# Two changes in a fused hybrid block: the MoE token gather with one-hot weights and moving residual rows, and the transposed matrix of the triangular inverse made by transposes

### What is the reference?

```python
def step(state, inp):                       # RWKV-7, per token
    r_t, w_t, k_t, v_t, kk_t, a_t = inp
    sa = jnp.einsum('bhvk,bhk->bhv', state, -kk_t)
    state = (state * w_t[:, :, None, :]
             + sa[..., None] * (kk_t * a_t)[:, :, None, :]
             + v_t[..., None] * k_t[:, :, None, :])
    return state, jnp.einsum('bhvk,bhk->bhv', state, r_t)
...
def expert_block(args):                     # tokens of one expert
    tok_b, w_b, e = args
    xb = xf[tok_b]
    hgl = xb @ w1[e] + b1[e]                # w1: 1024 x 2048
    x_glu = jnp.minimum(hgl[:, :D_FF], SWIGLU_LIMIT)
    x_lin = jnp.clip(hgl[:, D_FF:], -SWIGLU_LIMIT, SWIGLU_LIMIT)
    act = (x_lin + 1.0) * (x_glu * jax.nn.sigmoid(SWIGLU_ALPHA * x_glu))
    return (act @ w2[e] + b2[e]) * w_b[:, None]   # w2: 1024 x 1024
out = jnp.zeros_like(xf).at[tok_buf].add(ys.reshape(-1, D))
```

### What was edited?

In the gather the one-hot matrix (128 tokens x 64 slots) becomes PE's weight and the residual rows move through it, 512 columns at a time, into the two halves of bank 6: four products instead of sixteen. The result has token slots on partitions, so ACT copies it to SBUF (XGR) and PE turns it with four transposes; these stand in the middle of W2 (k == 4), and with them the transposes of this item's one-hot, which stood between the scatter and the hidden values' transposes and now go to bank 4. On ACT the copy of XGR comes ahead of the two sigmoids, and a one-element sigmoid opens each item. DVE multiplies the first half of the activations right after its own factors. ACTT takes the place of LIN. In the inverse, levels 0 to 3 make X Y only; DVE adds it to X, PE transposes the new X in 16 transposes, and ACT copies these to X^T.

```diff
@@ -181,7 +181,9 @@
         HS = T34[:, 0:1024]
         TP = T34[:, 1024:2048].rearrange("p (c w) -> p c w", c=KC)
         XG = GQK[:, 0:512].rearrange("p (k s) -> p k s", k=KC)
-        GLU, LIN, SIG, ACTT = (AY[:, 512 * i:512 * (i + 1)].rearrange("p (k s) -> p k s", k=KC) for i in range(4))
+        GLU, LIN, SIG = (AY[:, 512 * i:512 * (i + 1)].rearrange("p (k s) -> p k s", k=KC) for i in range(3))
+        ACTT = LIN
+        XGR = AY[:, 1536:2048]
         YS = YB[:, 0:512]
         B1T = GQK[:, 512:512 + NE * 16].rearrange("p (e c g) -> p e c g", e=NE, g=2)
         GATE = GQK
@@ -247,6 +249,7 @@
             sem("gt_ok"), sem("gtt_ps"), sem("gates_ok"))
         b1_ps, b1_ok = sem("b1_ps"), sem("b1_ok")
         oh_ok, ohg_ok, gathered, xg_ok = sem("oh_ok"), sem("ohg_ok"), sem("gathered"), sem("xg_ok")
+        xgr_ok, xgt_ps = sem("xgr_ok"), sem("xgt_ps")
         h0_ps, w1_used, hs0, hs1 = sem("h0_ps"), sem("w1_used"), sem("hs0"), sem("hs1")
         scattered, ohgt_ps, ohgt_ok, t_ps, t_ok = sem("scattered"), sem("ohgt_ps"), sem("ohgt_ok"), sem("t_ps"), sem("t_ok")
         glu_ok, sig_ok, act_ok, w2_used, ys_ok = sem("glu_ok"), sem("sig_ok"), sem("act_ok"), sem("w2_used"), sem("ys_ok")
@@ -649,6 +652,12 @@
             act.wait_ge(mat_ok, 8)
             act.activation(GSIG, GG, ACT.Sigmoid).then_inc(gsig, 1)
 
+            act.wait_ge(x1t_ok, 8)
+            for lv in range(4):
+                for g in range(4):
+                    act.wait_ge(xx_ps, 8 * lv + 4 + g + 1)
+                    act.activation(XT_[:, 4 * g:4 * g + 4, :], bank(2 * g).rearrange("p (m w) -> p m w", m=4), ACT.Copy).then_inc(x1t_ok, 1)
+
             for g in range(4):
                 act.wait_ge(mv_ps, g + 1)
                 act.activation(AY4[:, g // 2, 4 * (g % 2):4 * (g % 2) + 4, 64:128],
@@ -682,19 +691,24 @@
             act.wait_ge(gtt_ps, 1)
             act.wait_ge(zero_ps, 2)
             act.activation(OHGT[:, :], bank(7)[:, 0:T], ACT.Copy).then_inc(gt_ok, 1)
+            act.wait_ge(gathered, 1)
+            act.activation(XGR, bank(6), ACT.Copy).then_inc(xgr_ok, 1)
             act.wait_ge(cnt_ok, 1)
 
             def item(i):
 
+                act.activation(SM[:, 126:127], SM[:, 100:101], ACT.Sigmoid)
                 act.wait_ge(h0_ps, i + 1)
                 act.activation(HS[:, 0:512].rearrange("p (j q) -> p j q", j=4), bank(4).rearrange("p (q j) -> p j q", j=4),
                                ACT.Copy).then_inc(hs0, 1)
-                act.wait_ge(ohgt_ps, i + 1)
-                act.wait_ge(scattered, i + 1)
-                act.activation(OHGT[:, :], bank(7)[:, 0:T], ACT.Copy).then_inc(ohgt_ok, 1)
+                act.wait_ge(gathered, i + 2)
+                act.activation(XGR, bank(6), ACT.Copy).then_inc(xgr_ok, 1)
                 for g in range(2):
                     act.wait_ge(glu_ok, i * 2 + (g + 1))
                     act.activation(SIG[:, 4 * g:4 * g + 4], GLU[:, 4 * g:4 * g + 4], ACT.Sigmoid, scale=1.702).then_inc(sig_ok, 1)
+                act.wait_ge(ohgt_ps, i + 1)
+                act.wait_ge(scattered, i + 1)
+                act.activation(OHGT[:, :], bank(4)[:, 0:T], ACT.Copy).then_inc(ohgt_ok, 1)
                 act.wait_ge(w2_used, i * W2C + W2C)
                 act.activation(YS, bank(7), ACT.Copy).then_inc(ys_ok, 1)
 
@@ -893,12 +907,13 @@
                 for g in range(4):
                     if lv == 4 and g == 2:
                         gla_state(1)
-                    dve.wait_ge(xx_ps, 4 * lv + g + 1)
+                    dve.wait_ge(xx_ps, 8 * lv + g + 1)
                     if lv < 4:
-                        signal(dve.tensor_tensor(X_[:, 4 * g:4 * g + 4, :], bank(2 * g + 1).rearrange("p (m w) -> p m w", m=4),
-                                                 X_[:, 4 * g:4 * g + 4, :], ALU.add), xx_ok)
-                    link(dve.tensor_tensor(XT_[:, 4 * g:4 * g + 4, :], bank(2 * g).rearrange("p (m w) -> p m w", m=4),
-                                           XT_[:, 4 * g:4 * g + 4, :], ALU.add), xx_ok)
+                        link(dve.tensor_tensor(X_[:, 4 * g:4 * g + 4, :], bank(2 * g + 1).rearrange("p (m w) -> p m w", m=4),
+                                               X_[:, 4 * g:4 * g + 4, :], ALU.add), xx_ok)
+                    else:
+                        link(dve.tensor_tensor(XT_[:, 4 * g:4 * g + 4, :], bank(2 * g).rearrange("p (m w) -> p m w", m=4),
+                                               XT_[:, 4 * g:4 * g + 4, :], ALU.add), xx_ok)
             for g in range(4):
                 dve.wait_ge(wu_ps, g + 1)
                 dve.tensor_copy(WU[:, :, g // 2, 4 * (g % 2):4 * (g % 2) + 4, :].rearrange("p w h d -> p h w d"),
@@ -1039,8 +1054,9 @@
                         ins.then_inc(oh_ok, 1)
 
             def gather_evac():
-                dve.tensor_tensor(XG, bank(6).rearrange("p (k s) -> p k s", k=KC),
-                                  col("norm_ffn", 0, 8).unsqueeze(2).broadcast_to([P, KC, SLOTS]), ALU.mult).then_inc(xg_ok, 1)
+                dve.tensor_tensor(XG.rearrange("p (h q) s -> p q h s", h=2), bank(6).rearrange("p (q h s) -> p q h s", q=4, h=2),
+                                  col("norm_ffn", 0, 8).rearrange("p (h q) -> p q h", h=2).unsqueeze(3).broadcast_to([P, 4, 2, SLOTS]),
+                                  ALU.mult).then_inc(xg_ok, 1)
 
             one_hot(0, 0)
 
@@ -1048,7 +1064,7 @@
             dve.wait_ge(gvg_ok, 4)
             link(dve.tensor_copy(B1T.rearrange("p e c g -> p g c e"), bank(5).rearrange("p (g c e) -> p g c e", g=2, c=8)), b1_ok)
             dve.wait_ge(gtt_ps, 1)
-            dve.wait_ge(gathered, 1)
+            dve.wait_ge(xgt_ps, 1)
             gather_evac()
 
             def item(i, b, e, nb_, ne_):
@@ -1076,12 +1092,10 @@
                     dve.wait_ge(lin_ok, i * 2 + (g + 1))
                     dve.scalar_tensor_tensor(out=LIN[:, cs], in0=LIN[:, cs], scalar=1.0, in1=GLU[:, cs], op0=ALU.add,
                                              op1=ALU.mult).then_inc(gl_ok, 1)
-                for g in range(2):
-                    cs = slice(4 * g, 4 * g + 4)
                     dve.wait_ge(gl_ok, i * 2 + (g + 1))
                     dve.wait_ge(sig_ok, i * 2 + (g + 1))
                     dve.tensor_tensor(ACTT[:, cs], LIN[:, cs], SIG[:, cs], ALU.mult).then_inc(act_ok, 1)
-                dve.wait_ge(gathered, i + 2)
+                dve.wait_ge(xgt_ps, i + 2)
                 gather_evac()
 
             def experts(nb):
@@ -1318,7 +1332,8 @@
                         pe.wait_ge(att_ok, 2)
                         pe.wait_ge(gate_ok, 2)
                     if lv:
-                        pe.wait_ge(xx_ok, 2 * (4 * (lv - 1) + g + 1))
+                        pe.wait_ge(xx_ok, 4 * (lv - 1) + g + 1)
+                        pe.wait_ge(x1t_ok, 8 + 4 * (lv - 1) + g + 1)
                     for q in range(4):
                         ins = mm(bank(2 * g)[:, P * q:P * (q + 1)], MT[:, 4 * g + q, 0:P], X_[:, 4 * g + q, :])
                     ins.then_inc(y_ps, 1)
@@ -1330,16 +1345,22 @@
                         gla_state(1)
                         gla_added(1)
                     pe.wait_ge(y_ok, 4 * lv + g + 1)
-                    if lv < 4:
+                    for q in range(4):
+                        if lv < 4:
+                            ins = mm(bank(2 * g + 1)[:, P * q:P * (q + 1)], XT_[:, 4 * g + q, :], Y_[:, 4 * g + q, :])
+                        else:
+                            ins = mm(bank(2 * g)[:, P * q:P * (q + 1)], Y_[:, 4 * g + q, :], XT_[:, 4 * g + q, :])
+                    ins.then_inc(xx_ps, 1)
+                if lv < 4:
+                    for g in range(4):
+                        pe.wait_ge(xx_ok, 4 * lv + g + 1)
                         for q in range(4):
-                            mm(bank(2 * g + 1)[:, P * q:P * (q + 1)], XT_[:, 4 * g + q, :], Y_[:, 4 * g + q, :])
-                    for q in range(4):
-                        ins = mm(bank(2 * g)[:, P * q:P * (q + 1)], Y_[:, 4 * g + q, :], XT_[:, 4 * g + q, :])
-                    ins.then_inc(xx_ps, 1)
+                            ins = pe.transpose(bank(2 * g)[:, P * q:P * (q + 1)], X_[:, 4 * g + q, :], ID[:, :])
+                        ins.then_inc(xx_ps, 1)
 
             for g in range(4):
                 t = g // 2
-                pe.wait_ge(xx_ok, 2 * 16 + g + 1)
+                pe.wait_ge(xx_ok, 16 + g + 1)
                 for q in range(4):
                     h = 4 * (g % 2) + q
                     ins = mm(bank(2 * g)[:, 64 * q:64 * (q + 1)], MT[:, 4 * g + q, 256:384], Vt[:, 512 * t + 64 * h:512 * t + 64 * (h + 1)])
@@ -1476,11 +1497,18 @@
             open_sums(1)
 
             def gather():
-                for k in range(KC):
-                    for t in range(TT):
-                        ins = mm(bank(6)[:, SLOTS * k:SLOTS * (k + 1)], paired(XB3[:, t, :], k), OH3[:, t, :],
-                                 k == 0 and t == 0, t == 1, True)
+                for t in range(TT):
```

(26 more changed lines are left out.)

### What does the profiler show before the change?

How to read it: one execution, slowest core, us unless ns; L and a number is a source line. 1 busy time by engine, 2 the same in 40 slices (tenths; PEclk the granted TensorE clock), 3 DMA queues, 4 the chain that set the end, 5 groups by cost and what they waited for, 6 DMA issues and landing times.

```text
span 1253.9 us, 15922 instructions
## 1 busy us (share of the span) xinstructions
PE 1197.7 (96%) x6347; PEld 646.7 (52%) x6347; DVE 345.4 (28%) x772; ACT 232.4 (19%) x353; POOL 57.9 (5%) x102
## 2 busy tenths in 40 slices
PE   6999899998999999999999999999999999999996
PEld 5877798653544444445444444444454444444452
DVE  1362775621221111222211111111223111111122
ACT  3233100110211211121111121111121121111123
POOL 7003700000000000000000000000000000000000
PEclk9999999988999999999999999999999999999999
DMA  9501002975999999999999999999999999999950
GB/s 317 178 1 34 26 1 107 371 283 209 413 429 428 430 427 428 429 429 428 428 429 429 428 429 429 429 428 429 429 428 429 429 428 429 429 429 429 429 237 34
DMA packets 41811, 431.99 MB, mean 345 GB/s; under 512 B 5268, under 2 KB 8664, under 8 KB 16664
## 3 DMA queue, kind: packets, MB, share of 16 engines
q1 hardware_dynamic: 41784, 431.63, 82.4%
HBM read 430.57 MB, written 1.05 MB: 344 GB/s over the span
## 4 chain that ended last, share of the span: by engine, by line
PE 72%; DMA 23%; POOL 1%; DVE 1%; issue 1%; ACT 1%; SPq 0%; ACTq 0%; DVEq 0%; POOLq 0%
PE ps L1129 69%; DMA ring<-in_w_dram 23%; PE ps L1533 1%; PE ps L1143 1%; PE ps L1527 1%; POOL ring L509 1%; POOL ring L508 0%; POOL ring L507 0%; DMA xb<-in_x_dram 0%; PE ps L1230 0%; ACT t L531 0%; PE ps L1467 0%; DVE bu L743 0%; DVE xb L752 0%; SPq L305 0%
## 5 line engine op out<-in xcount | busy, mean ns | idle before, releaser
L1129 PE MATMUL ps<-ring,ay 128*64 128x512 f32 x1024 | 229.1, 596 | 13.1 <-DMA ring<-in_w_dram 12.0
L1129 PE MATMUL ps<-ring,gqk 128*64 128x512 f32 x1024 | 224.8, 597 | 8.3 <-issue 5.6
L1063 DVE COPY t<-ps 128x512 f32<-128x512 f32 x32 | 22.1, 691 | 634.8 <-PE ps L1129 634.8
L1129 PEld LDWEIGHTS ps<-ring,gqk 128*64 128x64 f32 x1024 | 80.0, 138 | 150.1 <-issue 145.1
L1129 PEld LDWEIGHTS ps<-ring,ay 128*64 128x64 f32 x1024 | 73.5, 137 | 144.9 <-issue 139.6
L1129 PE MATMUL ps<-oh,xb 128*128 128x64 f32 x1056 | 128.2, 280 | 0.0
L1129 PEld LDWEIGHTS ps<-oh,xb 128*128 128x128 f32 x1056 | 127.4, 197 | 1.0 <-issue 1.0
L690 ACT ACTIVATE t<-ps 128x512 f32<-128x512 f32 x32 | 19.1, 597 | 365.3 <-PE ps L1129 365.3
L1129 PE MATMUL ps<-ring,bu 128*128 128x512 f32 (+1 forms) x224 | 83.8, 533 | 1.1 <-DVE bu L745 1.0
L1129 PE MATMUL ps<-ring 128*128 128x128 f32 (+5 forms) x556 | 70.7, 288 | 1.5 <-POOL ring L509 1.5
L699 ACT ACTIVATE yb<-ps 128x512 f32<-128x512 f32 x32 | 19.1, 597 | 271.0 <-PE ps L1129 271.0
(11 more groups left out here) (288 smaller groups left out, 886.3 us busy)
## 6 DMA issues: line engine op xcount, KB each, us to landing
ring<-in_w_dram SPq DMA_DIRECT2D x128, 2048.0 KB, 22.9
lg<-in_w_dram SPq DMA_DIRECT2D x16, 2048.0 KB, 25.2
ka<-in_w_dram SPq DMA_DIRECT2D x16, 2048.0 KB, 28.3
bu<-in_w_dram SPq DMA_DIRECT2D x16, 2048.0 KB, 28.3
bkv<-in_w_dram SPq DMA_DIRECT2D x16, 2048.0 KB, 30.5
ring<-in_w_in_dram SPq DMA_DIRECT2D x5, 2048.0 KB, 17.4
ring<-in_w_out_dram SPq DMA_DIRECT2D x1, 4096.0 KB, 14.4
ring<-in_w_ple_gate_dram SPq DMA_DIRECT2D x1, 4096.0 KB, 32.7
```

The source lines that it names most:

```text
L1063: dve.tensor_copy(HS[:, 512:1024].rearrange("p (j q) -> p j q", j=4), bank(5).rearrange("p (q j) -> p j q", j=4)).then_inc(hs1, 1)
L1129: return pe.matmul(out_, lhs, rhs, start=start, stop=stop, skip_group_check=shared)
```

### What were the times without the change?

| | before |
|---|---|
| median of 3 runs | 1256.03 us (1255.53 to 1256.35) |
| profiled execution, its own time | 1255.64 us |
| its span | 1253.9 us |
| PE busy | 1197.7 us (96%), 6347 matmuls |
| DVE busy | 345.4 us (28%) |
| ACT busy | 232.4 us (19%) |
| DMA | 431.99 MB, 345 GB/s over the span; queue share 82.4% |
| chain that ended last | PE 72%, DMA 23%, POOL 1%, DVE 1%, issue 1%, ACT 1% |

### Did it help?

The kernel needs nearly the same time, 0.48% less.

| | before | after |
|---|---|---|
| median | 1256.03 us (1254.9 to 1256.78, 7 runs) | 1249.43 us (1245.91 to 1251.93, 7 runs) |
| ratio | | 0.9952, 95% interval 0.9938 to 0.9967 |
| profiled execution: its time, its span | 1255.64, 1253.9 us | 1251.93, 1250.2 us |

What follows compares the result with a forecast made beforehand. The prediction took PE to bound the inverse and DMA the expert loop. It summed -7.3 (inverse) - 0.6 (ahead of the loop) + 0.2 (last item) = -7.7 us, to 1248.3 us, likely between 1245.8 and 1251.5.

Steps and rivals of the forecast that it cites:

- three small terms: Outside the inverse: -0.6 us ahead of the expert loop, nothing in the loop, about +0.2 us in the last item.
- Transposes in place of products, on a stretch that only PE bounds: Inverse, levels 0 to 3: 64 products (14.3 us) give way to 64 transposes (7.0 us), -7.3 us.
- All of it reaches the end: The inverse's -7.3 us moves the whole end, lying ahead of the weight stream, which starts when the first item frees slots.
- The loop gives nothing: Expert loop: DMA is the limit at 428 GB/s, and PE's item stays under DMA's, so no gain.
- The gather falls to half, and W2's start gains little: Expert loop: gather from 3.88 to about 1.8 us, but W2 now waits for gather, 0.60 us copy, sigmoid and multiply.
- PE's own item comes out within 0.5 us of before: Expert loop: shorter gather against W2's longer wait and six transposes (0.65 us) inside W2; item still under DMA's.
- Ahead of the loop -0.6 us: Gather ahead of the loop shrinks from 4.08 to about 1.8 us; copy, turn and ACT queueing take back 1.6 us.
- Behind the stream +0.2 us: The last item, after the weight stream, changes by about +0.2 us.
- The strongest way to a slower kernel: Expert loop: longer gather-to-activation chain pushes PE's item above DMA's, some 0.4 us in 32 items, 1261 us; slower: chance 0.03.

### Why was the prediction right in size, and where some of its terms missed?

The kernel became 6.6 us faster, 1256.03 to 1249.43, and 7.7 us had been forecast, 1248.3. **The main cause is the inverse.** With the inverse alone changed, the kernel took 1248.81 us beside 1256.04 for the kernel before, 7.2 us less; with the gather alone changed it took 1256.89, a ratio of 1.0006 (0.9997 to 1.0015). The three small terms all came out worse than forecast: -0.1 us for -0.6 ahead of the loop, +1.0 for nothing in it, +0.8 for +0.2 behind it. With the inverse's -7.3 that is -5.6 us by the profiles, and the medians' -6.6 has an interval from -7.8 to -4.1.

- *Transposes in place of products, on a stretch that only PE bounds: -7.3 us.* Right. 64 products of 0.224 us gave way to 64 transposes of 0.109. In the traces a level fell from 10.7 to 8.9 us, and the stretch from the start of the inverse into its last level from 46.5 to 39.2 us. The hop from PE over DVE back to PE and over ACT hid behind the other groups: the chain runs 7.15 us of products and 1.75 us of transposes in turn, with no wait between.
- *All of it reaches the end, since the weight stream starts only when the first item frees slots.* The outcome is right: the inverse alone gave 7.2 us at the end, and its loop took 880.3 us, as before (880.5). The reason is not quite so. The first chunk of expert weights was asked for at 218.31 us, 76 us ahead of the first item's first product (294.85). But this request comes behind the inverse too: with the inverse alone changed it came at 210.97 us, 7.3 us sooner.
- *The loop gives nothing, since the stream sets it.* Nearly right (+1.0 us), and tested. Kernels whose own item, where PE waits for no weights, takes 27.70, 28.23 and 26.83 us run from the first item to the last in 880.5, 881.5 and 879.1 us. With the first sigmoid put ahead of the new copy PE's item lost 1.40 us, and the loop only 2.4 us in all. The windows of each of these kernels show 428 to 429 GB/s at a DMA share of 1.01 from 400 us on. The Trainium skill, "DMA: Bandwidth & Descriptors", section "Bandwidth", puts the ceiling of the ports into SBUF at 435 GB/s; the 428 GB/s here lie just under it, and no run here tells what holds the stream at that rate.
- *The gather falls to half, and W2's start gains little.* Right. The gather went from 3.88 to 1.94 us. The Trainium skill, "TensorEngine Tiling (Array Packing)", section "Performance Considerations", advises the swap of the moving and the stationary operand together with column tiling where the moving side has 64 columns or fewer; the trace agrees for PE's time. But W2 had never waited for the gather's length: it waits for the activation, 4.76 us after the hidden values' transposes begin, and the old gather just filled that time. With the gather cut to an eighth and a filler of 1.7 us the item stayed at 27.70 us. After the change W2 starts after 4.56 us, 1.6 of them idle, since the sigmoid stands behind the copy of the gathered rows.
- *PE's own item comes out within 0.5 us of before.* It grew by 0.53 us, just outside. W2 starts 0.20 us sooner, the six transposes inside it lengthen it by 0.99 us where 0.65 had been forecast (7.11 to 8.10), and the 0.27 us that two of them had taken ahead of the hidden values' transposes are saved.
- *Ahead of the loop -0.6 us.* Too much. From the gather's start to W1's start it took 9.91 us before (284.94 to 294.85) and 9.83 after (279.98 to 289.81). The gather, its turn and its last evacuation ended 0.3 us sooner (5.09 and 4.83 us after its start). An idle stretch of PE ahead of the first W1, 5.60 us before and 5.82 after, took back the rest; from kernel to kernel it lies between 4.2 and 5.8 us, and its cause isn't known.
- *Behind the stream +0.2 us.* Too small. From the last item's transposes to the end it took 60.4 us before and 61.2 after, 60.4 with the inverse alone changed, and 61.2 with the gather alone changed: +0.8, by the gather. It is the same 0.99 us in W2, less the 0.20 by which W2 starts sooner.
- *The strongest way to a slower kernel, PE's item growing above the stream's.* It did not come: PE's own item of 28.23 us stayed below the 29.4 us that an item takes where PE waits for the stream. How much more it could have grown at no cost isn't shown. The changed kernel ran its last 12 items without a wait for weights, so there a longer item would have shown. What would have cost much is the idle gap that the change opened ahead of W2. At 1.6 us the granted clock stays at 1.00. With the gap at 2.15 us, by two small copies, the first half of W2 took 5.35 us for 3.65 in 26 of 31 items, and the kernel 1304.02 us, 55 us above the changed one. The changed kernel itself shows this twice, where a late weight chunk made the gap 2.18 us; behind a third such gap, of 2.17 us, the half took 3.65 us. In the timeline of its profile:

```profile
736.73 5.35 PE L1143 MATMUL ps<-ring,ay 128*64 128x512 f32 x16 [2.18 <-DMA ring<-in_w_dram]
...
795.46 3.65 PE L1143 MATMUL ps<-ring,ay 128*64 128x512 f32 x16 [2.17 <-DMA ring<-in_w_dram]
```

The forecast did not name this risk, and by the run with the longer gap 0.5 us more in the copy or the sigmoid would have turned the 6.6 us gain into a loss.

What stays open: the changed kernel's runs spread over 6.0 us and those of before over 1.9. The two slow halves of W2 (1.7 us each) may be a part of it, as their number can differ from run to run, but only one execution was profiled. In the profiles of the changed kernel and of the gather alone the first projection, ahead of all that was changed, took 23.20 and 22.85 us, and 20.99 in those of the kernel before and of the five other kernels tried, among them one that differs from the changed kernel only in ACT's order; that is no effect of the code, and its cause isn't known.

### What carries over to other kernels?

A product whose result is only the transpose of another result is cheaper as a PE transpose: in fp32 here 0.109 us for 0.224, and the longer path over DVE and ACT cost nothing with four groups in flight. Before shortening work on PE, look at what the next PE instruction waits for: the old gather lay in the shadow of the activation, and shortening it only bought idle time. In a loop that a weight stream sets, gains go to what lies ahead of the stream; and a gap on PE is to be kept short, by the order of the other engines' work or by filling it.

### What did the runs show of the hardware?

- PE's clock reacts to short gaps in an otherwise busy loop. Idle gaps of 1.6 to 1.7 us in every item left the granted clock at 1.00; gaps of 2.15 us were followed by a level of 0.50 and 1.7 us lost in 26 of 31 items, and by no loss in the other five; gaps of 3.30 us by 0.50 for some 6 us and up to 3.0 us lost (W2 10.1 us for 7.09). In a loop that the weight stream sets, such a loss need not reach the end: with the first sigmoid put ahead of the copy about 13 us were lost in this way, and the kernel took 1248.32 us beside 1249.43. The Trainium skill, "TensorE: Matmul & The Clock Gate", Part 1, says that the gate has only two states, half and full rate; the windows agree, with 0.50 and 1.00.
- Filler work can be worth more than it takes: 1.7 us of useless transposes in every item took the kernel before, with its gather cut to an eighth, from 1316.3 to 1255.0 us (a single run), because the idle time ahead of W2 fell from 3.30 to 1.68 us.
